# The causal mask of the attention scores, added on VectorE in place of on TensorE

### Which function is being tuned?

```
xn = rmsnorm(x);  z = xn @ w_in                    # B, C, X, Q, K, V, G_A, G_B
a  = (B * causal_dwconv3(C * X)) @ w_out_a
q, k = rmsnorm(Q per head), rmsnorm(K per head)    # 8 heads of 128
s_own = einsum('bhqd,bhkd->bhqk', q, k) * scale
s_own = where(kpos <= qpos, s_own, -inf)           # 256 tokens are one block: plain causal attention
b  = (softmax(s_own) @ V) @ w_out_b
h  = x + (sigmoid(G_A) * a + sigmoid(G_B) * b) @ w_o
out = h + (silu(g) * u) @ w_down                   # g, u = causal_dwconv3(rmsnorm(h) @ w_up) + bias
```

### Which lines change?

The two mask products of each head go, with the bf16 identity and mask. A float32 mask tile of 128x2x128 is made instead (zeros in its first half, -3e38 above the diagonal in its second). VectorE's reduce_max becomes a tensor_tensor_reduce that reads scores from PSUM and the mask from SBUF, writes their sum to the probs tile and yields the row maximum. ScalarE takes the exponentials in place in that tile. The next head's scores now wait for the maxima in place of the exponentials, and the wait for the probs buffer moves from ScalarE to VectorE. The two waits for ident_ready count 1 in place of 3.

```diff
@@ -84,8 +84,7 @@
         gates = sb("gates", [P, 2, KT, SEQ])
         prm = sb("prm", [P, PC_ALL])
         ident = sb("ident", [P, P])
-        ident_bf = sb("ident_bf", [P, P], BF16)
-        mask_bf = sb("mask_bf", [P, P], BF16)
+        mask = sb("mask", [P, 2, P])
         ones = sb("ones", [P, P])
         diag = sb("diag", [P, TT, P])
         r_row = sb("r_row", [P, SEQ])
...
@@ -267,16 +267,14 @@
         def _(pool):
             pool.memset(ones[:], 1.0).then_inc(ones_ready, 1)
             pool.memset(ident[:], 0.0).then_inc(zeroed, 1)
-            pool.memset(ident_bf[:], 0.0).then_inc(zeroed, 1)
-            pool.memset(mask_bf[:], 0.0).then_inc(zeroed, 1)
+            pool.memset(mask[:], 0.0).then_inc(zeroed, 1)
             pool.memset(half[:], -0.5).then_inc(half_ready, 1)
-            pool.wait_ge(zeroed, 3)
-            for m in (ident, ident_bf):
-                pool.affine_select(out=m[:], in_=m[:], compare_op=ALU.not_equal, fill=1.0, base=0,
-                                   pattern=[[-1, P]], channel_multiplier=1).then_inc(ident_ready, 1)
-
-            pool.affine_select(out=mask_bf[:], in_=mask_bf[:], compare_op=ALU.is_ge, fill=MASKED, base=0,
+            pool.wait_ge(zeroed, 2)
+            pool.affine_select(out=ident[:], in_=ident[:], compare_op=ALU.not_equal, fill=1.0, base=0,
                                pattern=[[-1, P]], channel_multiplier=1).then_inc(ident_ready, 1)
+
+            pool.affine_select(out=mask[:, 1, :], in_=mask[:, 1, :], compare_op=ALU.is_ge, fill=MASKED, base=0,
+                               pattern=[[-1, P]], channel_multiplier=1).then_inc(mask_ready, 1)
             pool.wait_ge(half_ready, 1)
             pool.wait_ge(x_rms_step, 1)
             pool.tensor_tensor(rx[:], sst[:], half[:, 0:TT], ALU.pow).then_inc(x_rms, 1)
...
@@ -389,11 +387,9 @@
                 if u:
                     split_step(n - 1)
                 act.wait_ge(negmax_ready, u + 1)
-                if u >= 2:
-                    act.wait_ge(probs_turned, u - 1)
-                act.activation(probs[:, par, 0:2, :], score_ps[:, 0:SEQ].rearrange("p (a k) -> p a k", a=2), ACT.Exp,
+                act.activation(probs[:, par, 0:2, :], probs[:, par, 0:2, :], ACT.Exp,
                                bias=negmx[:, par, 0:1], scale=SCALE, accum_out=psums[:, par, 0:1])
-                act.activation(probs[:, par, 2, :], score_ps[:, SEQ:SEQ + P], ACT.Exp,
+                act.activation(probs[:, par, 2, :], probs[:, par, 2, :], ACT.Exp,
                                bias=negmx[:, par, 1:2], scale=SCALE, accum_out=psums[:, par, 1:2]).then_inc(exp_done, 1)
                 if u + 1 < HEADS:
                     take_qkT(u + 1)
...
@@ -644,8 +640,14 @@
                 if u + 2 < HEADS:
                     norm_qk(u + 2)
                 dve.wait_ge(scores_ready, u + 1)
-                dve.reduce_max(mx[:, par, 0:1], score_ps[:, 0:SEQ], AX_X)
-                dve.reduce_max(mx[:, par, 1:2], score_ps[:, SEQ:SEQ + P], AX_X).then_inc(max_found, 1)
+                if u == 0:
+                    dve.wait_ge(mask_ready, 1)
+                if u >= 2:
+                    dve.wait_ge(probs_turned, u - 1)
+                dve.tensor_tensor_reduce(probs[:, par, 0:2, :], score_ps[:, 0:SEQ].rearrange("p (a k) -> p a k", a=2), mask[:],
+                                         1.0, MASKED, ALU.add, ALU.max, mx[:, par, 0:1])
+                dve.tensor_tensor_reduce(probs[:, par, 2, :], score_ps[:, SEQ:SEQ + P], mask[:, 1, :],
+                                         1.0, MASKED, ALU.add, ALU.max, mx[:, par, 1:2]).then_inc(max_found, 1)
                 dve.wait_ge(max_found, u + 1)
                 dve.tensor_scalar(negmx[:, par, :], mx[:, par, :], -SCALE, None, ALU.mult).then_inc(negmax_ready, 1)
                 if u:
...
@@ -945,12 +947,10 @@
             def scores(h):
                 pe.wait_ge(qkT_ready, h + 1)
                 if h:
-                    pe.wait_ge(exp_done, h)
+                    pe.wait_ge(max_found, h)
                 q, k = qkT[:, h % 2, 0, :], qkT[:, h % 2, 1, :]
-                pe.matmul(score_ps[:, 0:SEQ], q[:, P:SEQ], k, start=True, stop=False)
-                pe.matmul(score_ps[:, P:SEQ], ident_bf[:], mask_bf[:], start=False, stop=True)
-                pe.matmul(score_ps[:, SEQ:SEQ + P], q[:, 0:P], k[:, 0:P], start=True, stop=False)
-                pe.matmul(score_ps[:, SEQ:SEQ + P], ident_bf[:], mask_bf[:], start=False, stop=True).then_inc(scores_ready, 1)
+                pe.matmul(score_ps[:, 0:SEQ], q[:, P:SEQ], k, start=True, stop=True)
+                pe.matmul(score_ps[:, SEQ:SEQ + P], q[:, 0:P], k[:, 0:P], start=True, stop=True).then_inc(scores_ready, 1)
 
             def turn_probs(h):
                 pe.wait_ge(probs_ready, h + 1)
```

More of the change, by code:

```diff
@@ L164, in build @@
         zeroed, ones_ready, ident_ready, half_ready = sem("zeroed"), sem("ones_ready"), sem("ident_ready"), sem("half_ready")
+        mask_ready = sem("mask_ready")
         xT_landed = [sem(f"xT_landed{i}") for i in range(len(XT_PARTS))]
@@ L579, in _ @@
                               ALU.mult, ALU.add).then_inc(x_rms_step, 1)
-            dve.wait_ge(ident_ready, 3)
+            dve.wait_ge(ident_ready, 1)
             broadcast_rms(rx, x_rms, 1)
@@ L925, in qkv_section @@
                         if first and slot == 3:
-                            pe.wait_ge(ident_ready, 3)
+                            pe.wait_ge(ident_ready, 1)
                             broadcast("x", 1)
```

### What does the profiler show before the change?

One profiled execution on the slowest core, in us unless ns is written; L12 is line 12 of the kernel. 1 busy time (PEld: TensorE's weight loads), 2 busy tenths in 40 slices (PEclk: granted clock), 3 DMA queues, 4 the chain that ended last, 5 costly groups with the idle time before them and its releaser, 6 DMA issues.

```text
span 464.9 us, 6685 instructions
## 1 busy us (share of the span) xinstructions
PE 458.3 (99%) x2430; PEld 390.6 (84%) x2430; DVE 357.9 (77%) x465; ACT 258.2 (56%) x318; POOL 11.9 (3%) x21
## 2 busy tenths in 40 slices
PE   8899999999999999999999999999999999999997
PEld 7788888888888888888888788888888888888885
DVE  4869674877775579868778578989988888987874
ACT  6767654554553745356455337667655655655631
POOL 1000040000000000000000020000000000000000
PEclk9999999999999999999999999999999999999999
DMA  8966954343435445544776255246655555555002
GB/s 246 394 239 221 354 185 180 104 168 114 158 103 194 168 170 182 181 180 171 275 281 221 92 180 187 85 159 223 250 183 180 180 180 186 180 186 219 41 0 90
DMA packets 14561, 84.76 MB, mean 182 GB/s; under 512 B 1616, under 2 KB 2000, under 8 KB 5072
## 3 DMA queue, kind: packets, MB, share of 16 engines
q1 hardware_dynamic: 14544, 84.53, 51.0%
HBM read 83.47 MB, written 1.05 MB: 182 GB/s over the span
## 4 chain that ended last, share of the span: by engine, by line
PE 93%; DVE 3%; DMA 2%; SPq 1%; ACT 1%; issue 0%
PE bank L869 40%; PE bank L871 20%; PE bank L852 9%; PE bank L854 9%; PE bank L853 9%; DMA raw<-stream 2%; DVE gates L575 1%; SPq L217 1%; PE bank L941 1%; PE bank L950 1%; PE bank L968 1%; DVE qkv L845 1%; PE bank L960 1%; SPq L221 1%; PE bank L952 0%; PE bank L1013 0%
## 5 line engine op out<-in xcount | busy, mean ns | idle before, releaser
L869 PE MATMUL bank<-acts,w_hi 128*128 128x512 f32 (+1 forms) x800 | 285.5, 400 | 0.0
L871 PE MATMUL bank<-acts,w_lo 128*128 128x256 f32 (+1 forms) x800 | 224.6, 281 | 0.0
L536 DVE TENSOR_TENSOR w_lo<-raw,w_hi 128x2048 fp32r<-128x2048 f32 x74 | 169.1, 2289 | 36.2 <-ACT w_hi L304 35.8
L869 PEld LDWEIGHTS bank<-acts,w_hi 128*128 128x128 f32 x800 | 150.4, 188 | 36.6 <-DVE acts L754 0.3
L304 ACT ACTIVATE w_hi<-raw 128x2048 fp32r<-128x2048 f32 x74 | 141.2, 1914 | 25.1 <-PE bank L854 15.0
L871 PEld LDWEIGHTS bank<-acts,w_lo 128*128 128x128 f32 x800 | 151.1, 189 | 0.4
L852 PE MATMUL bank<-w_hi,acts 128*128 128x512 f32 x216 | 86.0, 398 | 2.2 <-DVE w_lo L544 2.1
L853 PE MATMUL bank<-w_lo,acts 128*128 128x512 f32 x216 | 84.8, 393 | 0.0
L854 PE MATMUL bank<-w_hi,acts 128*128 128x512 f32 x216 | 84.8, 393 | 0.0
L852 PEld LDWEIGHTS bank<-w_hi,acts 128*128 128x128 f32 x216 | 40.9, 189 | 12.2 <-DVE w_lo L544 3.2
L854 PEld LDWEIGHTS bank<-w_hi,acts 128*128 128x128 f32 x216 | 41.0, 190 | 9.0
(11 more groups left out here) (102 smaller groups left out, 260.7 us busy)
## 6 DMA issues: line engine op xcount, KB each, us to landing
raw<-stream SPq DMA_DIRECT2D x74, 1024.0 KB, 4.8
raw<-stream SPq DMA_DIRECT2D x12, 256.0 KB, 6.5
x_tok<-x SPq DMA_DIRECT2D x4, 256.0 KB, 5.9
out<-qkv SPq DMA_DIRECT2D x4, 256.0 KB, 2.1
qkv<-xT SPq DMA_DIRECT2D x3, 256.0 KB, 6.0
qkv<-norm_ffn SPq DMA_DIRECT2D x1, 512.0 KB, 6.8
qkv<-xT SPq DMA_DIRECT2D x1, 132.0 KB, 2.3
qkv<-xT SPq DMA_DIRECT2D x1, 128.0 KB, 3.2
```

The lines of the kernel that those rows point to most:

```text
L536: dve.tensor_tensor(w_lo[:, slot, :], raw[:, slot, :], w_hi[:, slot, :].bitcast(F32), ALU.subtract).then_inc(lo_ready, 1)
L869: pe.matmul(pair[:, a, :], w_hi[:, slot, tile_cols], both, start=k == 0, stop=False)
L871: last = pe.matmul(cross, w_lo[:, slot, tile_cols], hi, start=False, stop=k == KT - 1)
```

### How long did it take before?

| | |
|---|---|
| time, median of 3 (lowest, highest) | 466.48 us (466.41, 467.63) |
| the profiled execution: its time, its span | 467.0 us, 464.9 us |
| TensorE products busy | 458.3 us, 99% of the span |
| VectorE, ScalarE, GpSimd busy | 357.9, 258.2, 11.9 us |
| chain that ended last | PE 93%; DVE 3%; DMA 2%; SPq 1%; ACT 1% |
| granted TensorE clock | 1.00 |
| from 90 to 110 us: TensorE, VectorE, ScalarE busy | 20.00, 15.89, 11.22 us |

### What did the forecast say?

TensorE was taken to bound the kernel in the attention stage, busy without a gap from 70 to 150 us. Eight heads gaining 0.16 us each make 1.3 us: 466.48 - 1.3 = 465.2 us, range 464.6 to 466.2.

### Faster or slower?

Run time stayed within half a per cent, down by 0.31%.

The changed kernel takes 465.18 us (median of 22 runs, 464.5 to 468.27) against 466.88 us for the kernel before (median of 22 runs, 465.88 to 469.58). The ratio is 0.9969, with a 95% interval of 0.9957 to 0.9981: faster by 0.31%, between 0.9 and 2.0 us. The profiled execution took 464.87 us, with a span of 462.9 us.

What follows compares the result with a forecast made beforehand.

Steps and rivals of the forecast that it cites:

- What a mask product costs: TensorE queue in attention: not its 219 ns duration, since products overlap; scores to transposes 0.82 us, same shapes without masks 0.66.
- the 0.16 us of a head: TensorE, attention: each head gains 0.16 us from scores to transposes without the mask products, eight heads 1.3 us.
- the price of the reduction: VectorE row maxima: fused instruction takes about the reduction's 425 ns, even if reading out its maximum adds 0.1 us.
- the slack: Attention, between finished probabilities and their transposes: 3.5 us of VectorE delay hidden; ScalarE's SBUF reads cost nothing reaching TensorE.
- VectorE several times slower: Fused instruction in attention: several times slower than the reduction, VectorE half a microsecond behind per head, about 470 us; slower 0.05.

### Why was the prediction right, and where its margins were off?

**The time.** The prediction was 465.2 us, 0.28% less, from a gain of 1.3 us. Measured were 465.18 us against 466.88 and a ratio of 0.9969 (0.9957 to 0.9981). The main cause is the shorter queue on TensorE: with the sixteen mask products alone left out of the kernel before, its attention went from 67.97 to 66.66 us and the time to 0.9967 of before (0.9947 to 0.9987), and with the products put back into the changed kernel the attention took 67.98 us and the time was 1.0009 of before (0.9991 to 1.0027). That the median came within 0.02 us of the forecast is luck in part: the forecast starts from 466.48 us, a median of 3, and the kernel before has 466.88 over 22 executions; by the medians the gain was 1.7 us and not 1.3.

**What a mask product costs.** The prediction refused the 219 ns that the profile gives each and took what TensorE's queue needs from start to start: 0.82 us from a head's scores to the next transposes with masks, against 0.66 for two products of the same shapes without. After the change that distance is 0.65 us, so 0.17 us less. At 219 ns each the sixteen would have given 3.5 us, and the attention shrank by 1.24.

**Where the 0.16 us of a head come from.** The prediction took the sum from a neighbouring pair without splitting it. The runs split it. In the kernel before, the second score product starts 0.06 us after the first mask product, yet needs 0.27 us itself; without a mask product ahead of it, it needs 0.22. The weight loads show why. In the timeline of the kernel before:

```profile
109.61 0.10 PEld L951 LDWEIGHTS bank<-mask_bf,ident_bf 128*128 128x128 bf16 x1
109.82 0.22 PE L951 MATMUL bank<-mask_bf,ident_bf 128*128 128x128 bf16 x1
109.82 0.30 PEld L952 LDWEIGHTS bank<-qkT 128*128 128x128 f32 x2
109.88 0.44 PE L952 MATMUL bank<-qkT 128*128 128x128 f32 x2
110.04 0.10 PEld L953 LDWEIGHTS bank<-mask_bf,ident_bf 128*128 128x128 bf16 x1
```

and of the kernel after:

```profile
108.02 0.30 PEld L952 LDWEIGHTS bank<-qkT 128*128 128x128 f32 x2
108.35 0.41 PEld L953 LDWEIGHTS bank<-qkT 128*128 128x128 f32 x2
```

Before, the bf16 weights of the mask are loaded behind the first score product, and the float32 weights of the second can only follow when the mask product starts (109.82), which gives way to the second score product 0.06 us later, while one such load takes 0.19 us. After, they are loaded from 108.35 on, behind the 256 columns of the first score product, and are there in time. Leaving out only the first mask product brought a head from 0.82 to 0.71 us, leaving out only the second from 0.82 to 0.76: 0.055 us for each product's columns, and 0.055 more for the load that the first one holds up. Over eight heads, 0.16 us each is 1.3 us. In the trace seven heads gained 0.17 or 0.18 us from one head's scores to the next; the second gained 0.02, as it was already 0.07 us shorter than the others before (7.81 against 7.88) and lost 0.09 us after the change, as told below. The second mask product holds up the load of the transposes behind it in the same way, and yet they take 0.25 us with it or without. Their loads are shorter (0.14 us against 0.19), which may be why; no run tests that. The Trainium skill, in "TensorE: Matmul & The Clock Gate", section "Step-by-step: what each phase is for", has the weights of the next product loaded while the present one streams, and 55.6 ns from start to start at 128 columns; the trace agrees, with 0.05 to 0.06 us from a mask product to what follows it.

**Almost nothing gave it back.** TensorE was busy in every microsecond of the attention before and after, and the part behind it stayed the same: 321.28 and 321.23 us. So the gain reached the end, as predicted, but for 0.09 us in the second head.

**VectorE.** The prediction took the fused instruction at the price of the reduction, and at most 0.1 us more for reading out the maximum. Right: 426 ns against 425, and 83 ns for the read-out. From the start of the first maximum to the negated maxima it is 0.68 us in place of 0.65 (82.27 to 82.95, and 82.99 to 83.64 before). The Trainium skill, in "VectorE: DVE Perf Modes", section "Two Vector instructions with no wait between them", says that an operation that also writes out its accumulator is two instructions; the trace shows the second one as a row of its own.

**The step that was off: the slack.** The prediction said that 3.5 us of delay on VectorE would be hidden, and that ScalarE's reading from SBUF in place of PSUM would cost nothing that reaches TensorE. Both were read from heads in the middle. The first head has far less room: after the change its probabilities are ready at 84.92 us (the last division, 84.64 plus 0.28) and the transposes that read them start at 85.67, which leaves 0.75 us. Tighter still is another link. Behind the first head's exponentials ScalarE copies the second head's queries and keys (qkT), and the next scores need that copy. In the changed kernel:

```profile
84.40 0.46 ACT L369 ACTIVATE qkT<-bank,prm 128x256 f32<-128x256 f32 x1
84.91 0.30 PEld L952 LDWEIGHTS bank<-qkT 128*128 128x128 f32 x2
84.93 0.68 PE L952 MATMUL bank<-qkT 128*128 128x256 f32 x2
```

and in the kernel before with the mask products alone left out:

```profile
87.42 0.48 ACT L371 ACTIVATE qkT<-bank,prm 128x256 f32<-128x256 f32 x1
87.95 0.30 PEld L950 LDWEIGHTS bank<-qkT 128*128 128x128 f32 x2
88.05 0.60 PE L950 MATMUL bank<-qkT 128*128 128x256 f32 x2
```

In the changed kernel the copy ends at 84.86 us, and the weight load starts only 0.02 us ahead of its product, where it is 0.11 in the other heads. That product then takes 0.52 us of the queue (84.93 to 85.45) in place of 0.43. With the mask products alone left out the load comes 0.10 us ahead, and the product takes 0.44 us. The chain from the first head's scores to the end of the copy is 6.67 us in the changed kernel and 6.59 with the products alone left out (6.58 before): the exponentials took 0.08 us more, the maxima 0.03. So the work that moved did cost TensorE about 0.09 us, once; the attentions of 66.73 and 66.66 us differ by little less. In the kernel before, the copy ended 0.22 us ahead of its load (85.48 to 85.70). With the mask products alone left out these are 0.05 us (87.90 to 87.95), so the shorter queue had used up the room, and the slower chain then held the load up. VectorE several times slower, and about 470 us, did not come.

**What the runs leave open.** The traces show 1.24 us in the attention, and 1.31 with the mask products alone left out. The medians differ by 1.7 us, the ratio of 0.9969 gives 1.45, and its interval holds 1.3 as well. The attention began anywhere from 74.94 to 78.06 us in the profiled executions, after the same products on TensorE in all of them. With the setup of the kernel before unchanged it began at 75.65, 78.06, 75.14 and 75.28. So a few tenths of a microsecond more or less from the start can't be given to the change. By the interval it can't be said either whether the gain is over or under 0.3%.

### What carries over to other kernels?

Where TensorE's queue is full, price a small product by the distance from its start to the next start in the timeline, and find a pair of the same shapes without it elsewhere in the same trace to read the cost after removal. A short product also delays the weight load behind it: one with 128 bf16 columns ahead of a float32 product cost 0.11 us, the same one ahead of a group of transposes 0.055. Moving its work to another engine is free as long as the whole chain behind it, on every engine, has room in every head. Look at the first one too, where the pipeline is not yet running ahead, and measure its room against the shortened queue: here 0.22 us between copy and load shrank to 0.05, and 0.09 us were lost.

### What was not expected?

ScalarE's exponentials became slower by reading SBUF in place of PSUM: 510 ns against 475 over 256 columns, and 387 against 358 over 128, which makes about 0.06 us a head. It was hidden in seven heads; in the first it is most of the 0.09 us that reached TensorE. The Trainium skill, in "VectorE: DVE Perf Modes", section "The TRN2 errata — SBUF-src ops pay a fixed extra latency per instruction", gives ScalarE 224 cycles plus the columns from SBUF and 172 from PSUM, at 1.2 GHz, so an estimate of 43 ns by that page; the trace agrees in direction, with 29 to 35 ns, and the measured figures are the ones to use.
